# Second feed-forward block: gate and up as plain fp32 matmuls in place of split fp32r ones

**Trace summary.** How to read it: one execution, slowest core, us unless ns; L and a number is a source line. 1 busy time by engine, 2 the same in 40 slices (tenths; PEclk the granted TensorE clock), 3 DMA queues, 4 the chain that set the end, 5 groups by cost and what they waited for, 6 DMA issues and landing times.

```text
span 1066.0 us, 14517 instructions; the slowest of 8 cores (1056.2 to 1066.0 us)
## 1 busy us (share of the span) xinstructions
PE 990.0 (93%) x4962; PEld 820.0 (77%) x4962; DVE 653.4 (61%) x819; ACT 376.2 (35%) x482; POOL 498.3 (47%) x215
## 2 busy tenths in 40 slices
PE   4999999999999999977999999899979997899995
PEld 3888888888888888765888888688867766788884
DVE  2965465465455555464797986664543327777775
ACT  4523323323233233232454322333432304445552
POOL 2467666765865855533484543002420103555551
PEclk9999999999999999988999999999989997899998
DMA  7244545455365264799965542014622126766630
GB/s 208 92 139 151 185 139 170 165 167 180 128 198 178 105 206 164 179 276 283 279 204 188 181 130 98 1 40 156 257 79 61 35 100 234 247 236 232 233 119 23
DMA packets 52782, 171.73 MB, mean 161 GB/s; under 512 B 4303, under 2 KB 10071, under 8 KB 46823
## 3 DMA queue, kind: packets, MB, share of 16 engines
q1 hardware_dynamic: 52711, 170.80, 48.3%
HBM read 136.91 MB, written 33.88 MB: 160 GB/s over the span
## 4 chain that ended last, share of the span: by engine, by line
PE 80%; DVE 7%; issue 6%; SPq 3%; DMA 3%; ACT 1%; DVEq 0%; ACTq 0%
PE bank L718 12%; PE bank L720 12%; PE bank L719 12%; PE bank L805 5%; PE bank L807 5%; PE bank L806 5%; PE bank L1320 3%; PE bank L1321 3%; PE bank L1322 3%; SPq L461 2%; PE bank L2263 2%; DVE f_h_split L2410 2%; PE bank L1394 2%; PE bank L2284 2%; DVE f_w_low L2219 2%
## 5 line engine op out<-in xcount | busy, mean ns | idle before, releaser
L625 POOL TENSOR_TENSOR f_w_low<-f_w_raw,f_w_hi 128x1024 fp32r<-128x1024 f32 x43 | 111.3, 2589 | 150.8 <-DVE f_s_raw L840 131.0
L2219 POOL TENSOR_TENSOR f_w_low<-f_w_raw,f_w_hi 128x1024 fp32r<-128x1024 f32 x33 | 82.1, 2499 | 103.8 <-ACT f_w_hi L2214 103.8
L631 POOL TENSOR_TENSOR f_s_low<-f_s_raw,f_s_hi 128x1024 fp32r<-128x1024 f32 x40 | 107.5, 2688 | 0.0
L2263 PE MATMUL bank<-f_x,f_w_hi 128*128 128x288 f32 x352 | 95.8, 343 | 2.7 <-DVE f_w_low L2219 1.7
L687 POOL TENSOR_TENSOR f_T_low<-f_T_raw,f_hi_T 128x1024 fp32r<-128x1024 f32 x20 | 51.8, 2602 | 77.4 <-ACT f_hi_T L524 77.4
L2264 PE MATMUL bank<-f_x,f_w_low 128*128 128x144 f32 x352 | 83.3, 237 | 0.0
L2264 PEld LDWEIGHTS bank<-f_x,f_w_low 128*128 128x128 f32 x352 | 70.8, 201 | 3.7
L2263 PEld LDWEIGHTS bank<-f_x,f_w_hi 128*128 128x128 f32 x352 | 69.9, 199 | 4.2 <-issue 3.3
L2214 ACT ACTIVATE f_w_hi<-f_w_raw 128x1024 fp32r<-128x1024 f32 x66 | 66.6, 1045 | 0.0
L718 PE MATMUL bank<-f_extra_hi,f_s_hi 128*128 128x512 f32 x160 | 63.4, 396 | 0.0
L718 PE MATMUL bank<-x_split,f_s_hi 128*128 128x512 f32 x160 | 63.2, 395 | 0.0
(11 more groups left out here) (342 smaller groups left out, 2700.8 us busy)
## 6 DMA issues: line engine op xcount, KB each, us to landing
f_w_raw<-ffn_in SPq DMA_DIRECT2D x22, 1536.0 KB, 7.7
f_w_raw<-ffn_in SPq DMA_DIRECT2D x43, 512.0 KB, 5.9
h_rows<-f_h_full SPq DMA_DIRECT2D x22, 512.0 KB, 4.7
f_d_sums<-ffn_in SPq DMA_DIRECT2D x10, 1024.0 KB, 9.0
h_sums_rows<-f_h_sums SPq DMA_DIRECT2D x10, 1024.0 KB, 9.1
d_sums_rows<-f_d_sums SPq DMA_DIRECT2D x10, 1024.0 KB, 3.8
f_S_raw<-h_sums_rows SPq DMA_DIRECT2D x20, 512.0 KB, 5.8
f_T_raw<-d_sums_rows SPq DMA_DIRECT2D x20, 512.0 KB, 6.7
```

The costliest lines, as they stand in the source:

```text
L625: pool.tensor_tensor(flat(b_.w_lo[s][j]), flat(raw), flat(b_.w_hi[s][j]).bitcast(F32), SUB)\
L631: pool.tensor_tensor(b_.s_lo[s][:, x, :, :], b_.s_raw[s][:, x, :, :], b_.s_hi[s][:, x, :, :].bitcast(F32), SUB)\
L2219: eng.tensor_tensor(self.low[s][:, j, :, :], self.raw[s][:, j, :, :], self.high[s][:, j, :, :].bitcast(F32), ALU.subtract)\
L2263: pe.matmul(both, self.high[s][:, j, k, :], self.x[:, :, k, :], start=k == 0, stop=True, skip_group_check=k > 0)
```

**Old kernel.**

- time, median of 3: 1070.02 us
- the profiled execution: 1067.53 us, span of its slowest core 1066.0 us
- busy over the span: PE 93%, DVE 61%, ACT 35%, POOL 47%
- first gate matmul of the second block: starts at 893.9 us
- 920 to 1040 us, in stretches of 20 us: PE busy 17.96 to 18.26 us, DVE 14.70 to 16.47, ACT 8.59 to 11.06, POOL 8.75 to 12.34, granted clock 1.00
- L2410, split of 128x16 of h, DVE: x21, mean 1206 ns
- L2219, low parts of 128x1024: DVE x33, mean 1217 ns; POOL x33, mean 2499 ns
- L2214, rounding of 128x1024, ACT: x66, mean 1045 ns
- L2401, sums of halves, DVE: x44, means 448 and 457 ns
- L2284, L2299 to L2301, down matmuls of 512 columns: starts 0.23 us apart
- last down matmul of the block: starts at 1054.00 us

**Reference program.**

```python
def _swiglu(x, w_gate, w_up, w_down):
    return (jax.nn.silu(x @ w_gate) * (x @ w_up)) @ w_down

def _decoder_layer(x, ...):
    x = _layer_norm(DN_ALPHA * x + 0.5 * _swiglu(x, f1g, f1u, f1d), ln_g[0], ln_b[0])
    m, ... = _mixer(x, w_in, w_out, ...)
    x = _layer_norm(DN_ALPHA * x + m, ln_g[1], ln_b[1])
    x = _layer_norm(DN_ALPHA * x + 0.5 * _swiglu(x, f2g, f2u, f2d), ln_g[2], ln_b[2])
```

**Change tried.** Gate and up of the second block are computed by one plain fp32 matmul per contraction step, with the raw weights and an unsplit x; their sums are read straight from PSUM by ScalarE (silu) and VectorE (product). Only the down weights are still rounded and split, all low parts on VectorE; GpSimd has no part in the block. A slot holds the raw tile (12 KB a partition, the down part of which the low part overwrites) and one high part (4 KB), so there are eight slots of 16 KB instead of six of 24 KB, and five tiles instead of three are loaded at the point where the mixer's input is no longer needed.

```diff
-SLOTS = 6
+SLOTS = 8
...
-        self.x = m.put("f2_x", [P, 2, KT, OWN], F32R)
+        self.x = m.put("f2_x", [P, KT, OWN])
...
-        for f in range(1, 4):
+        for f in range(1, 6):
             self.load(sp, f)
...
-    def round(self, act, f, some=(GATE, UP, DOWN)):
+    def round_down(self, act, f):
...
-        for j in some:
-            act.activation(self.high[s][:, j, :, :], self.raw[s][:, j, :, :], ACT.Copy).then_inc(self.rounded, 1)
...
+        act.activation(self.high[s][:, :, :], self.raw[s][:, DOWN, :, :], ACT.Copy).then_inc(self.rounded, 1)
...
     def multiply(self, pe, f):
         s = f % SLOTS
+        pe.wait_ge(self.loaded[s], 16 * (f // SLOTS) + 16)
+        if f == 0:
+            pe.wait_ge(self.x_dec, 1)
         if f >= 2:
-            pe.wait_ge(self.summed, 2 * (f - 1))
+            pe.wait_ge(self.silu_done, f - 1)
+            pe.wait_ge(self.h_done, f - 1)
         for j in (GATE, UP):
...
             for k in range(KT):
                 if f == 0 and j == GATE and k % HALF_K == 0:
-                    pe.wait_ge(self.x_lo, 2 + k // HALF_K)
-                pe.matmul(both, self.high[s][:, j, k, :], self.x[:, :, k, :], start=k == 0, stop=True, skip_group_check=k > 0)
-                mm = pe.matmul(high, self.low[s][:, j, k, :], self.x[:, 0, k, :], start=False, stop=True, skip_group_check=True)
+                    pe.wait_ge(self.x_own[k // HALF_K], 1)
+                mm = pe.matmul(out, self.raw[s][:, j, k, :], self.x[:, k, :], start=k == 0, stop=k == KT - 1)
...
         for f in range(FT):
-            act.wait_ge(self.summed, 2 * f + 1)
-            act.activation(self.silu[f % 2][:, :], self.silu[f % 2][:, :], ACT.Silu).then_inc(self.silu_done, 1)
-            if f + self.AHEAD < FT:
-                self.round(act, f + self.AHEAD, (GATE, UP))
+            act.wait_ge(self.gate_up, 2 * f + 1)
+            act.activation(self.silu[f % 2][:, :], self.sums(f, GATE), ACT.Silu).then_inc(self.silu_done, 1)
...
-        self.low_part(dve, 0, DOWN)
-        self.lows(dve, 1, False)
+        for f in range(self.AHEAD):
+            self.low_down(dve, f)
         for f in range(FT):
-            for j, to in ((GATE, self.silu[f % 2]), (UP, self.h[f % 2])):
-                _, both = self.parts(f, j)
-                dve.wait_ge(self.gate_up, 2 * f + j + 1)
-                dve.tensor_reduce(to[:, :], both.rearrange("p i n -> p n i"), AX.X, ALU.add).then_inc(self.summed, 1)
             dve.wait_ge(self.silu_done, f + 1)
-            dve.wait_ge(self.summed, 2 * f + 2)
-            dve.tensor_tensor(self.h[f % 2][:, :], self.silu[f % 2][:, :], self.h[f % 2][:, :], ALU.mult).then_inc(self.h_done, 1)
-            if f + self.AHEAD < FT:
-                self.low_part(dve, f + self.AHEAD, GATE)
+            dve.wait_ge(self.gate_up, 2 * f + 2)
+            dve.tensor_tensor(self.h[f % 2][:, :], self.sums(f, UP), self.silu[f % 2][:, :], ALU.mult).then_inc(self.h_done, 1)
...
-    def gpsimd(self, pool):
-        for f in range(FT):
-            self.lows(pool, f, True)
```

More of the change, by code:

```diff
@@ L2138, in __init__ @@
         put = lambda name, where, shape, dtype=F32: Layout(nc, where).put("f2_" + name, shape, dtype)
[L2139 to L2143, removed]
+        self.raw = [put(f"w{n}", where, [P, 3, KT, P]) for n, where in enumerate(at["slots"])]
+        self.low = [put(f"w_low{n}", where + 4 * DOWN * D_MODEL, [P, KT, P], F32R) for n, where in enumerate(at["slots"])]
+        self.high = [put(f"w_hi{n}", where + 4 * 3 * D_MODEL, [P, KT, P], F32R) for n, where in enumerate(at["slots"])]
         self.rows2 = put("rows2", at["rows2"], [P, 2, D_MODEL])
@@ L2168, in __init__ @@
         self.loaded = [sem(f"loaded{n}") for n in range(SLOTS)]
[L2169 to L2172, removed]
+        self.rounded, self.w_low = sem("rounded"), sem("w_low")
+        self.turned, self.x_dec, self.x_own = sem("turned"), sem("x_dec"), [sem(f"x_own{n}") for n in range(2)]
+        self.gate_up, self.silu_done, self.h_done, self.h_hi, self.h_lo = map(sem, (
+            "gate_up", "silu_done", "h_done", "h_hi", "h_lo"))
         self.downed, self.stored = sem("downed"), sem("stored")
@@ L2190, in sync @@
         sp.wait_ge(*mix.tensor_steps.done("projected", 2))
-        for f in range(1, 4):
+        for f in range(1, 6):
             self.load(sp, f)
         sp.wait_ge(mix.state_ended, PAIRS)
-        self.load(sp, 4)
+        self.load(sp, 6)
         mix.store_states(sp)
@@ L2198, in sync @@
         sp.wait_ge(mix.states_stored, 32)
-        self.load(sp, 5)
+        self.load(sp, 7)
         sp.dma_start(self.rows3[:, :, :], self.i["ln_rows"][2].rearrange("r p d -> p r d")).then_inc(self.rows_loaded[1], 16)
@@ L2206, in sync, with low_down @@
         sp.wait_ge(self.stored, 32)
-    def round(self, act, f, some=(GATE, UP, DOWN)):
+    def round_down(self, act, f):
         s = f % SLOTS
         act.wait_ge(self.loaded[s], 16 * (f // SLOTS) + 16)
-        for j in some:
-            act.activation(self.high[s][:, j, :, :], self.raw[s][:, j, :, :], ACT.Copy).then_inc(self.rounded, 1)
-    def low_part(self, eng, f, j):
+        act.activation(self.high[s][:, :, :], self.raw[s][:, DOWN, :, :], ACT.Copy).then_inc(self.rounded, 1)
+    def low_down(self, dve, f):
         s = f % SLOTS
[L2218 to L2229, removed]
+        dve.wait_ge(self.rounded, f + 1)
+        dve.tensor_tensor(self.low[s][:, :, :], self.raw[s][:, DOWN, :, :], self.high[s][:, :, :].bitcast(F32), ALU.subtract)\
+            .then_inc(self.w_low, 1)
     def turn(self, pe):
@@ L2246, in turn, with sums @@
             mm.then_inc(self.turned, 1)
-    def parts(self, f, j):
-        bank = self.core.banks[2 * (f % 2) + j]
-        return bank[:, 0:OWN], bank[:, 0:2 * OWN].rearrange("p (i n) -> p i n", i=2)
+    def sums(self, f, j):
+        return self.core.banks[2 * (f % 2) + j][:, 0:OWN]
     def multiply(self, pe, f):
         s = f % SLOTS
+        pe.wait_ge(self.loaded[s], 16 * (f // SLOTS) + 16)
+        if f == 0:
+            pe.wait_ge(self.x_dec, 1)
         if f >= 2:
-            pe.wait_ge(self.summed, 2 * (f - 1))
+            pe.wait_ge(self.silu_done, f - 1)
+            pe.wait_ge(self.h_done, f - 1)
         for j in (GATE, UP):
-            high, both = self.parts(f, j)
-            self.wait_low(pe, f, j)
+            out = self.sums(f, j)
             for k in range(KT):
                 if f == 0 and j == GATE and k % HALF_K == 0:
-                    pe.wait_ge(self.x_lo, 2 + k // HALF_K)
-                pe.matmul(both, self.high[s][:, j, k, :], self.x[:, :, k, :], start=k == 0, stop=True, skip_group_check=k > 0)
-                mm = pe.matmul(high, self.low[s][:, j, k, :], self.x[:, 0, k, :], start=False, stop=True, skip_group_check=True)
+                    pe.wait_ge(self.x_own[k // HALF_K], 1)
+                mm = pe.matmul(out, self.raw[s][:, j, k, :], self.x[:, k, :], start=k == 0, stop=k == KT - 1)
                 if k == KT - 1:
@@ L2271, in weights_down @@
         s = f % SLOTS
-        return [t[s][:, DOWN, :, :].rearrange("p k n -> p (k n)") for t in (self.high, self.low)]
+        return [t[s][:, :, :].rearrange("p k n -> p (k n)") for t in (self.high, self.low)]
     def down_decode(self, pe, f, n):
         if n == 0:
-            self.wait_low(pe, f, DOWN)
+            pe.wait_ge(self.w_low, f + 1)
             pe.wait_ge(self.h_lo, 2 * f + 2)
@@ L2329, in scalar @@
         self.mix.copy_own_state(act)
-        self.round(act, 0)
+        self.round_down(act, 0)
         for n in (1, 0):
             self.norm2[n].deviation(act)
-        for n in range(3):
-            self.turned_high(act, n)
-        self.round(act, 1)
+        act.wait_ge(self.turned, 1)
+        act.activation(self.x[:, :, P:OWN], self.core.banks[2][:, 0:KT * DEC].rearrange("p (k n) -> p k n", k=KT), ACT.Copy)\
+           .then_inc(self.x_dec, 1)
+        act.wait_ge(self.turned, 2)
+        act.activation(self.x[:, 0:HALF_K, 0:P], self.turned_own(0), ACT.Copy).then_inc(self.x_own[0], 1)
+        self.round_down(act, 1)
         for f in range(FT):
-            act.wait_ge(self.summed, 2 * f + 1)
-            act.activation(self.silu[f % 2][:, :], self.silu[f % 2][:, :], ACT.Silu).then_inc(self.silu_done, 1)
-            if f + self.AHEAD < FT:
-                self.round(act, f + self.AHEAD, (GATE, UP))
+            act.wait_ge(self.gate_up, 2 * f + 1)
+            act.activation(self.silu[f % 2][:, :], self.sums(f, GATE), ACT.Silu).then_inc(self.silu_done, 1)
             act.wait_ge(self.h_done, f + 1)
@@ L2345, in scalar @@
             if f + self.AHEAD < FT:
-                self.round(act, f + self.AHEAD, (DOWN,))
+                self.round_down(act, f + self.AHEAD)
         act.wait_ge(self.downed, FT)
@@ L2350, in scalar, with turned_own @@
             self.norm3[n].deviation(act)
[L2352 to L2369, removed]
+    def turned_own(self, half):
```

(30 more changed lines are left out.)

**Outcome.** New time over old: 0.9763, so faster.

The kernel now takes 1046.92 us (median of 5 runs) where the kernel before takes 1070.51 us (5 runs). The ratio is 0.9763, 95% interval 0.9747 to 0.9779. The profiled execution took 1045.61 us, its slowest core 1044.1 us.

A forecast was written before the change was run, and what follows sets the result against it. TensorE was taken to bound the kernel in the second feed-forward block. About 12 us from the waits, about 6 us at the start and 0.45 us in the closing chain made about -18: 1070 - 18 = 1052 us, 8 in 10 between 1045 and 1062.

The forecast's parts named there:

- TensorE's work per contraction step is the same: Second feed-forward block: one plain 144-column matmul takes 0.24 to 0.25 us a step, at most 3 us more in all.
- The wait for h goes: Second block's tiles: h is ready while the next gate runs; period 6.87 to 6.3 us, saving about 12 us.
- The reason for the wait: Second block: h's split comes late off VectorE, from PSUM sums, low parts and slow 16-column operations beside GpSimd; mostly 0.65 us.
- The start gives back 6 us besides: First two tiles, 21 us for about 10 us of work: fewer low parts and no GpSimd beside state updates return about 6 us.
- The closing chain: Closing chain: it loses a sum of 0.45 us.
- The rival: Second block: plain fp32 weight loads do not hide, a step costs 0.33 us, 30 us added, 1082 us; slower given 0.06.

**Why the prediction was right, and which reason in it was not.**

The forecast was 1052 us, between 1045 and 1062; 1046.92 us was measured. Point by point:

- **TensorE's work per contraction step is the same.** Nearly. The forecast took two records of about 0.12 us from plain matmuls of 64 and 128 columns, 0.24 to 0.25 us a step, and 0.244 us was measured (a tile of 6.23 us less ten down matmuls at 0.233 us, by 16). The Trainium skill (FP8 and Floating Point Precision, TensorE Precision Notes) states four passes for true fp32; 0.244 us is 585 cycles at 2.4 GHz for 144 columns, 4.1 a column, which agrees. What the forecast had wrong is the split pair: it took 0.24 to 0.245 us from starts inside a tile, but with split matmuls and nothing to wait for a whole tile took 6.04 us, 0.232 us a pair, and not 6.2. So the plain form costs 0.19 us a tile more, about 4 us over 22 tiles. The forecast named at most 3 us of this kind and then left it out of its sum.
- **The wait for h goes, 12 us in 21 periods.** The period fell from 6.87 to 6.23 us, where 6.3 was forecast; sixteen periods gave 10.3 us. That the number fits is partly luck: the wait that went was 0.83 us a tile (6.87 less 6.04), not 0.65, and the plain form took 0.19 us of it back, so two errors cancelled.
- **The reason for the wait was partly wrong.** The forecast blamed three things together: VectorE's sums of halves, its one or two low parts a tile, and its operations stretched beside GpSimd. Only the last did it in the steady tiles. With all low parts moved onto VectorE and GpSimd idle, VectorE was busy 16.4 of 20 us and TensorE waited for nothing there; the product took 309 instead of 1228 ns. Moving a low part out of the way of the splits with GpSimd still at work made the kernel 24 us slower (1095.32 against 1071.36 us), as the splits then started just behind GpSimd's operation and waited it out (1989 ns for the small one, 1159 before). The Trainium skill (SBUF — State Buffer, Who interferes with whom) states that a VectorE instruction with two SBUF inputs contends with a GpSimd one that reads SBUF, and that the order of issue decides which of the two is blocked. The traces agree: the stretched ones have two SBUF inputs and started while a GpSimd operation ran, and the sums read from PSUM keep their 0.45 us.
- **The start gives back 6 us besides.** The term was too small. The first five tiles took 30.3 us instead of 41.4, so they gave 11.1 us, where 6 and five periods' 0.57 us make 9. VectorE's updates of the mixer's states fell from 5.1 to 0.9 us, the down product of the first tile no longer waited 3.2 us, and the clock was at 1.00 from 900 us on, where it had been 0.67 from 900 to 910 us and 0.50 from 908 to 914 us. How the 11.1 us divide between waits and clock was not separated; the 6 us were too little for the two together.
- **The closing chain, 0.45 us.** The stretch up to the last down matmul of the block gave 0.1 us.
- **The rival, a step of 0.33 us and 1082 us,** in which the weight loads of plain matmuls do not hide, did not occur: a step took 0.244 us, with a load of 128 rows for each of its two records.

The main cause of the 23.6 us: TensorE's waits in the block, 18.3 us on a core before and 0.2 after, and the low clock that followed the early ones. From first to last gate or up matmul on one core the block took 155.4 us before and 134.7 after. With nothing changed but GpSimd's low parts moved onto VectorE it took 138.7 us, so about 17 of the 21 us come from GpSimd no longer holding up VectorE. With split matmuls and no low parts at all for gate and up it took 133.3 and 133.9 us on two chips, so the absence of those low parts in the first tiles is worth another 5 us, and the plain form gives about 1 us back. These shares compare blocks on different chips; the edited ones had less clock in their first tiles (0.69 to 0.83 in a window of 20 us), so they are if anything longer for it, and the 4 us from the periods at clock 1.00 is the better figure for what the plain form costs.

**What to carry to other kernels.**

Before work is taken off an engine, ask whether that engine waits for its neighbour: compare the mean of one operation with the same shape elsewhere in the trace, and try the move of GpSimd's work onto VectorE first, even when VectorE looks 75% busy, as its busy time may be waiting time; here that alone took 13.9 us off 1126. Reordering one queue beside a GpSimd that starts at set moments is a gamble on which comes first. Compare two forms of a matmul by the period of a whole tile in which nothing waits, not by two starts: plain fp32 looked as cheap as the split here and cost 0.19 us more in 6 us. The kernel with plain fp32 was still 24 us faster than the one before at full clock, as it ended the waits. Whether the split form with GpSimd's low parts on VectorE would come near it there was not run: its steady tiles are shorter (6.04 us), but its first ones waited 4.8 us.

**What the runs showed that was not expected.**

**On two chips the kernels with plain fp32 matmuls were granted less clock.** On the two chips that granted less to every kernel, core 1 from 1000 to 1040 us had 0.85 to 0.92 in the three runs whose block used plain fp32, and 1.00 in the four runs with split fp32r, with TensorE busy for all of it in each. On one of them the kernel after took 1141.10 us, 10.3 us more than the split kernel without low parts (1130.76) and 4.6 us more than the one with all low parts on VectorE (1136.53, with overlapping runs), though it waits least of the three. The longer period accounts for about 4 us of the 10.3 (an estimate, 22 tiles of 0.19 us); the rest goes with the clock. In its two profiles at full clock the kernel after ran its block at 1.00 from about 900 us to the block's end. The plain kernels also give VectorE and ScalarE less to do, and no run separates that from the form of the matmul. Why these chips granted them less stays open. The Trainium skill (TensorE: Matmul & The Clock Gate, Seeing it yourself) states a peak-current limit that takes a whole die to 13/16 of the clock, 0.81; the lowest windows, at 0.81, agree, while in the profile of the kernel after core 5 ran its block at 1.00 from 900 to 1020 us.

**One operation of 16 columns took up to 2.37 us** beside GpSimd (the kernel before, core 6), against 0.18 us without; in that one kernel the same operation took 0.16 us or 2.37 us, the long ones where it started just behind GpSimd's.
